# Another order for the last cache pages, the head squares and one weight split in the sample attention of a hybrid decoder step

### Which function is being tuned?

```python
def diff_attention(q, k, v, q_pos, k_pos, lam, lambda_init, subln):
    s = jnp.einsum("bqhmd,bkhmd->bhmqk", q, k) * (DH_D ** -0.5)
    s = jnp.where(k_pos[None, :] <= q_pos[:, None], s, -jnp.inf)
    p = jax.nn.softmax(s, axis=-1)
    a = p[:, :, 0] - lam * p[:, :, 1]
    o = jnp.einsum("bhqk,bkhv->bqhv", a, v)
    return rmsnorm(o, subln) * (1.0 - lambda_init)
...
    past_k = cache_k[l][page_table].reshape(bs, past_len, NH_D, DK_D)   # 8 sequences, 2 pages of 128 tokens each
    past_v = cache_v[l][page_table].reshape(bs, past_len, NH_D, DV_D)
...
    y_b = o.reshape(B, T, D_D) @ w_proj_b
    merged = jax.nn.sigmoid(g_a) * y_a + jax.nn.sigmoid(g_b) * y_b
```

### What does the change do?

The keys of b = 7 are loaded ahead of the values of b = 6 and 7, no longer behind them, and the last three page loads use buffers 0, 4, 3 (before, 3, 4, 0). Head squares 1 and 2 move behind the softmax exponentials of b = 0, and the later ones move down with them. At the end, the hi/lo split of the second `p_b` panel (slot 1) moves behind the statistics of the sample columns, and the norms and splits of single heads shift around it. TensorE's program stays as it was.

```diff
         PAGES = [(0, 0), (0, 1)]
-        for b in range(2, NB - 1):
+        for b in range(2, NB):
             PAGES += [(1, b - 2), (0, b)]
-        PAGES += [(1, NB - 3), (1, NB - 2), (1, NB - 1), (0, NB - 1)]
-
-        SLOTS = [i % 5 for i in range(13)] + [3, 4, 0]
+        PAGES += [(1, NB - 2), (1, NB - 1)]
+
+        SLOTS = [i % 5 for i in range(13)] + [0, 4, 3]
@@ ScalarE
-                for h in (1, 2) if b == 0 else ():
-                    head_square(h)
                 act.wait_ge(smax_ready, b + 1)
...
                 e.then_inc(sexp_ready, 1)
-                for h in ((3, 4), (5, 6), (7,))[b] if b < 3 else ():
+                for h in ((1, 2), (3, 4, 5), (6, 7))[b] if b < 3 else ():
                     head_square(h)
...
             split_hi(act, p_b, 0, 0)
-            act.wait_ge(sv_full, NB - 2)
-            split_hi(act, p_b, 0, 1)
             head_rstd(6)
             head_rstd(7)
             rows_out(1)
-            for h in range(4):
+            for h in range(3):
                 head_hi(h)
             act.wait_ge(ob_ready, 2)
             act.activation(ofac[:, :, NP_:T], qkv[:, 0:HD, NP_:T], ACT.Square).then_inc(osq_ready, 1)
+            head_hi(3)
             act.wait_ge(ring_full, len(jobs) + HD + 1)
             act.activation(ofac[:, :, NP_:T], ps[:, 4, 0:HD * NS].rearrange("p (h s) -> p h s", h=HD), ACT.Ln,
                            bias=con[:, C_EPS:C_EPS + 1], scale=1.0 / 128).then_inc(ring_act, 1)
             head_hi(4)
-            head_hi(5)
             act.wait_ge(ring_act, jobs.count("a") + 2)
             act.activation(ofac[:, :, NP_:T], ofac[:, :, NP_:T], ACT.Exp, scale=-0.5).then_inc(ofac_ready, 1)
-            for h in range(6, HD):
+            split_hi(act, p_b, 0, 1)
+            for h in range(5, HD):
                 head_hi(h)
@@ VectorE
             split_lo(v, p_b, 0, 0)
             at_out(NB - 1)
-            split_lo(v, p_b, 0, 1)
-            for h in range(3, HD):
+            for h in range(3, 7):
                 head_norm(h)
             back_out(1)
-            for h in range(6):
+            head_norm(7)
+            for h in range(4):
                 head_lo(h)
             v.wait_ge(ofac_ready, HD + 1)
             v.scalar_tensor_tensor(qkv[:, 0:HD, NP_:T], qkv[:, 0:HD, NP_:T], gsub, ofac[:, :, NP_:T], ALU.mult,
                                    ALU.mult).then_inc(on_ready, 1)
-            for h in range(6, HD):
+            head_lo(4)
+            split_lo(v, p_b, 0, 1)
+            for h in range(5, HD):
                 head_lo(h)
```

### What did one profiled run look like?

The page is one execution under the profiler, slowest core; times in us unless marked ns, Lnnn a source line. Parts: engine busy times, 40 slices in busy tenths (PEclk is TensorE's granted clock), DMA queues, the critical chain, the costliest instruction groups (busy, mean ns, idle before and its releaser), DMA issues.

```text
span 1718.9 us, 30602 instructions
## 1 busy us (share of the span) xinstructions
PE 1664.8 (97%) x12820; PEld 1571.5 (91%) x12820; DVE 765.6 (45%) x1150; ACT 554.3 (32%) x845; POOL 4.3 (0%) x20
## 2 busy tenths in 40 slices
PE   7999999999999999999999999989999999999996
PEld 7999999999988666999999977669999999999996
DVE  3333333333682433453336678664454333333332
ACT  5222222222332433442211257562234222222222
POOL 0000000000000000000000000000000000000000
PEclk8999999999999999999999999999999999999998
DMA  4322223322322740233333340553322332223231
GB/s 117 98 85 85 85 85 87 98 84 75 77 74 55 249 144 0 64 89 91 91 96 96 78 182 26 186 159 87 93 86 79 91 90 86 85 85 102 85 85 53
DMA packets 253837, 161.77 MB, mean 94 GB/s; under 512 B 8235, under 2 KB 246048, under 8 KB 253763
## 3 DMA queue, kind: packets, MB, share of 16 engines
q1 hardware_dynamic: 253616, 160.67, 32.2%
q10 hardware_dynamic: 146, 0.04, 0.0%
HBM read 143.14 MB, written 16.40 MB: 93 GB/s over the span
## 4 chain that ended last, share of the span: by engine, by line
PE 88%; ACT 3%; DVE 3%; DMA 2%; issue 1%; SPq 1%; ACTq 0%; DVEq 0%
PE ps L402 72%; PE ps L781 2%; PE ps L969 2%; PE ps L933 1%; PE ps L1257 1%; PE ps L1128 1%; PE ps L1185 1%; DMA Cb<-in_state_C 1%; PE ps L1018 1%; PE ps L1301 1%; PE ps L1113 1%; DVE small L2327 1%; PE ps L1182 1%; PE ps L1260 1%; DMA vecs<-in_subln 0%
## 5 line engine op out<-in xcount | busy, mean ns | idle before, releaser
L402 PE MATMUL ps<-xn_hi,w_hi 128*128 128x272 f32 (+1 forms) x2192 | 634.9, 290 | 4.7 <-DVE w_lo L374 2.6
L402 PE MATMUL ps<-xn_hi,w_lo 128*128 128x272 f32 (+1 forms) x2192 | 636.8, 290 | 0.0
L402 PE MATMUL ps<-xn_lo,w_hi 128*128 128x272 f32 (+1 forms) x2192 | 633.8, 289 | 0.0
L370 ACT ACTIVATE w_hi<-raw 128x1024 fp32r<-128x1024 f32 (+1 forms) x200 | 222.1, 1111 | 822.8 <-PE ps L402 818.2
L402 PEld LDWEIGHTS ps<-xn_hi,w_hi 128*128 128x128 f32 x2192 | 413.0, 188 | 6.3 <-DVE w_lo L374 3.1
L402 PEld LDWEIGHTS ps<-xn_hi,w_lo 128*128 128x128 f32 x2192 | 412.7, 188 | 0.0
L402 PEld LDWEIGHTS ps<-xn_lo,w_hi 128*128 128x128 f32 x2192 | 411.8, 188 | 0.0
L374 DVE TENSOR_TENSOR w_lo<-raw,w_hi 128x1024 fp32r<-128x1024 f32 (+1 forms) x200 | 257.5, 1288 | 214.8 <-ACT w_hi L370 214.2
L402 PE MATMUL ps<-h_lo,w_hi 128*128 128x280 f32 (+1 forms) x704 | 204.7, 291 | 0.0
L402 PE MATMUL ps<-h_hi,w_hi 128*128 128x280 f32 (+1 forms) x704 | 204.7, 291 | 0.0
L402 PE MATMUL ps<-h_hi,w_lo 128*128 128x280 f32 (+1 forms) x704 | 204.6, 291 | 0.0
(11 more groups left out here) (372 smaller groups left out, 2043.6 us busy)
## 6 DMA issues: line engine op xcount, KB each, us to landing
raw<-in_w_in SPq DMA_DIRECT2D x56, 512.0 KB, 3.9
raw<-in_ffn_w_gate SPq DMA_DIRECT2D x44, 512.0 KB, 3.8
raw<-in_ffn_w_up SPq DMA_DIRECT2D x44, 512.0 KB, 3.8
raw<-in_ffn_w_down SPq DMA_DIRECT2D x32, 704.0 KB, 4.5
Cb<-in_state_C SPq DMA_DIRECT2D x32, 256.0 KB, 4.0
out<-Cb SPq DMA_DIRECT2D x32, 256.0 KB, 3.1
pages<-in_cache_k SPq DMA_DIRECT2D x16, 512.0 KB, 4.5
pages<-in_cache_v SPq DMA_DIRECT2D x16, 512.0 KB, 4.7
```

What stands on the lines that cost most here:

```text
L370: act.activation(w_hi[s][:, 0:p.nk, :], raw[s][:, 0:p.nk, :], ACT.Copy).then_inc(hi_done[s], 1)
L402: mm = pe.matmul(ps[:, bank + half, 0:p.half], w[s][:, k, :], x[:, k0 + k, cols], start=first and k == 0 and a == 0, stop=last and k == p. ...
```

### How fast was the old version?

| what | value |
|---|---|
| median of 3 runs | 1720.7 us (1719.69 to 1721.09) |
| the profiled execution: its time, its span | 1720.7 us, 1718.9 us |
| TensorE busy | 1664.8 us (97%) |
| VectorE, ScalarE busy | 765.6 us (45%), 554.3 us (32%) |
| stage "sample" up to the first `w_proj_b` product | from 1084.5 us to 1156.1 us |
| one `w_hi` (L370, ScalarE), one `w_lo` (L374, VectorE), means | 1111 ns, 1288 ns |
| DMA in 1117 to 1124 us, and in 1131 to 1138 us | 303 GB/s, 138 GB/s |
| first two `p_b` panels requested | 1138.11 us, 1138.56 us |
| granted clock in 1138 to 1145, 1145 to 1152, 1152 to 1160 us | 1.00, 0.76, 1.00 |

### What was expected?

TensorE's fixed order was taken as the bound: its waits in this stage reach the end, since it is busy without a gap afterwards. 4.1, 1.2 and 3.3 us sum to 8.6 us, giving 1729.3 us, range 1725.5 to 1732.5.

### Did it help?

Run time went up by 0.72%.

The kernel after takes 1732.8 us (median of 7 runs, 1726.5 to 1735.2); the kernel before 1720.7 us. The ratio is 1.0072, with a 95% interval of 1.0050 to 1.0093: slower by 12 us, where 8.6 us were forecast, and 0.3 us above the stated range. The interval is 8.6 to 16.0 us, so this comparison alone doesn't tell the measured time from the forecast.

The account below looks back on a forecast made before the run.

Parts of the forecast that it names:

- The direction: Whole kernel: the change makes it slower, chance 0.93, against 0.05 for the same and 0.02 for faster.
- later head squares: Head sums 1 and 3: TensorE waits 2.7 and 2.75 us for their squares, 4.1 us new for both.
- later panels: Load queue: value loads behind the keys of b = 7 run into the first `p_b` panels, 1.2 us later.
- the late split: Slot-1 product: `w_hi` and `w_lo` follow the last exponential, so it starts about 1159.4, not 1156.09; 3.3 us of idle TensorE.
- the head copies moving around the split: Slot-1 split: its start, 1157.04, stays about unchanged, since one copy moves ahead of it and one behind.
- the sum itself: Whole kernel: 4.1, 1.2 and 3.3 us of TensorE delay add to 8.6 us, 0.5%.

### Why the prediction missed: the idle time was right, the clock behind it was left out

**The main cause.** The change makes TensorE wait at three new places, and the granted clock falls to half behind most of the long waits. Over the stretch from the first scores to the end of the first slot-1 product the kernel got 14.0 us longer in the first profiled execution and 10.9 us in a second one. With the three longest waits (head sums 1 and 3, the slot-1 product) filled by useless matmuls (the filled kernel) it got 8.4 and 8.6 us longer. So the waits cost some 8.5 us, and the half clock 5.6 us in one pair of executions and 2.3 us in the other; of these, 4.5 and 2.8 us lie where the filling acts, and the rest (1.1 us, and 0.5 us the other way) behind a wait that was not filled. On one chip the filled kernel took 1726.6 us and the kernel after 1731.4 us (ratios 1.0059 and 1.0096 to before, intervals apart).

**The direction and the three terms held.** The prediction priced later head squares at 4.1 us, later panels at 1.2 us and the late split at 3.3 us, 8.6 us in all, which is nearly the 8.4 us of the filled kernel, where only the new waits count (it keeps the half-clock stretch that the kernel before has too). That the sums agree so well is partly luck: the squares were priced 0.4 us too low and the panels about 0.4 us too high.
- Squares: with full clock, in the filled kernel, the stretch up to the probabilities of b = 7 grew by 4.5 us. Head sum 3 came 4.1 us later, the forecast; the other 0.4 us are the wait of head sum 6 for its square, which the prediction had not looked at.
- Panels: the page order alone made the stretch behind the probabilities of b = 7 0.77 us longer, and the device time 2 us (ratio 1.0001 to 1.0026). The mechanism was as told, value pages queued ahead of the panels; the term was a bit large.
- Split: the slot-1 product waited 3.14 us, and it started 6.86 us behind the matmul of the sample statistics where it started 3.56 us behind it before: 3.3 us later, as forecast. That the head copies moving around the split leave the time of its start unchanged held too.

**The step that failed is the sum itself.** It took every microsecond of idle TensorE as one microsecond of time and let the matmuls behind it run at their old durations, so the half clock stood in it at nothing, without a reason. In the kernel after they didn't: in the first profiled execution head sums 1 and 3 took 2.07 us and not about 1.1, and the matmuls of the slot-1 product started every 0.22 us and not every 0.12. How far the median then passed the stated range, 0.3 us, is chance: the kernel's own executions lie between 1726.5 and 1735.2 us. That the 8.6 us are too few is shown by the later runs side by side on one chip, where the slowdown is 13.9 to 19.2 us. The windows of the kernel after, cut to the slow stretches, show the granted clock that goes with it:

```profile
1088.70:1092.00 3.30, 3.30 (x10) 2.16 (x11) 1.12 (x4) 0.80 (x2) 0.00 (x0) 0.53 0.20 83
1098.70:1102.00 3.30, 3.27 (x14) 1.10 (x18) 1.09 (x4) 1.01 (x2) 0.00 (x0) 0.50 0.01 5
1124.00:1126.00 2.00, 2.00 (x22) 0.88 (x15) 0.42 (x2) 1.99 (x7) 0.00 (x0) 0.52 0.92 354
1150.75:1156.00 5.25, 5.25 (x34) 3.27 (x35) 2.72 (x5) 0.76 (x1) 0.00 (x0) 0.50 0.37 100
1166.90:1170.10 3.20, 3.20 (x17) 3.20 (x16) 2.92 (x5) 2.75 (x4) 0.00 (x0) 0.50 0.60 169
```

A clock of 0.50 is 1.2 of 2.4 GHz. The first two stretches begin right behind 2.76 and 2.79 us of idle TensorE, the last 0.7 us behind 3.14 us of it. Of the nine such waits of 2.76 to 3.14 us in four profiled executions (the kernel after twice, and the kernel before with only the squares moved or only the split late) eight were followed by half clock, at once or within 0.7 us; behind one, of 2.76 us, the clock stayed at 1.00. The kernel before had only one half-clock stretch here, some 2.4 us after 1.82 us of idle time:

```profile
1146.00:1149.70 3.70, 3.70 (x30) 2.18 (x30) 3.52 (x5) 2.36 (x5) 0.00 (x0) 0.54 0.79 214
```

This stretch was in view (clock 0.76 in 1145 to 1152 us) when the prediction was made, and the sum made no use of it. The Trainium skill describes the mechanism on the page "TensorE: Matmul & The Clock Gate", in the section "Part 1: The HAM clock gate (the "warmup" mystery)": a gate passes part of the clock pulses, by how busy the engine has been of late. The traces agree with it in the main, 0.50 behind eight of the nine waits and 1.00 behind the three waits once they are filled.

Not all of the slower matmuls reach the end: in the first profiled execution TensorE was busy 7.2 us longer, and the clock cost 5.6 us net, since part of it fell into waits that were there anyway (a wait of 1.77 us at b = 5 is gone in it).

**What stays open.** The size of the clock's share varies: the same stretch of the kernel after took 88.93 us in one execution and 85.87 us in another, with the same waits. Put into the kernel before one at a time, the moved squares cost about 8 us, the late split 7 and the page order 2, some 17 in all, where the whole change cost 12 us at first and 16 us on the chip of the later runs. The profiles also show half-clock stretches at b = 5 in some executions and not in others, in code that was not changed. And the device times side by side on one chip (16 us over before for the kernel after, 10 us for the filled one) lie some 2 to 6 us above what the stretch accounts for in the profiled executions. The intervals (13.9 to 19.2 us and 7.9 to 12.5 us) take in the stretch's 14.0, 8.4 and 8.6 us, but not the 10.9 us. In the eight profiled executions the first scores start anywhere from 1079.2 to 1087.4 us, behind work that no edit touches, so one execution of a kernel can't settle what the rest is.

### What carries over to other kernels?

A wait of TensorE of some 3 us in an otherwise busy stage should be priced twice: the wait, and then, as the likely case, matmuls behind it at twice their time; here the half clock added 2.3 to 5.6 us to some 8.5 us of waiting. Before a producer on another engine is moved behind a step that needs TensorE's result first, look at who consumes it in TensorE's fixed order: a square of 0.57 us, put behind an exponential, cost TensorE 2.8 us at one head sum because the exponential waits for the scores just ahead of it. When a trace shows both a wait and slower rows behind it, filling the wait with useless matmuls separates the two.

### What was not expected of the hardware?

Useless matmuls put into waits made the kernel faster: with 6 matmuls ahead of head sum 1, 6 ahead of head sum 3 and 7 ahead of the slot-1 product the time fell from 1731.4 to 1726.6 us on one chip, which is still 11 us above the kernel before. The half clock also came behind waits shorter than these: in the kernel before it followed a wait of 1.82 us, and with only the late split put into the kernel before one began behind waits of 1.77 and 0.72 us at b = 5, where the kernel before, with the same two waits, stayed at 1.00. Behind the same waits it comes in one execution and not in another: a wait of 2.76 us was once followed by full clock, and so was the 1.82 us one in the profile with only the late split.
